# A DRAM copy of the weight slots, written in the first token pass and reloaded in the later three

## The chip, the cores and the metric

The kernel runs on all 8 cores of one Trainium2 chip. Every core runs the same program on its own data: one prompt of 2048 tokens and 16 of the 128 sample rows; the weights are the same on every core, and each core reads them for itself. No core waits for another. The metric is the device time in microseconds (us) of the slowest core.

## The reference

One decoder layer with all its weights. Cut to what matters here (the products with weight matrices are what the change touches):

```python
D_MODEL = 1024; SEQ = 2048; D_FF = 2816; M_HEADS = 4; CONV_W = 3; P_DIM = 256
def swiglu(x, wi, wo):
    g, u = jnp.split(x @ wi, 2, axis=-1)
    return (jax.nn.silu(g) * u) @ wo

def decoder_layer(x, p, C0, n0, m0, conv_buf, ...):
    x = layer_norm(ALPHA * x + 0.5 * swiglu(x, ffn1_wi, ffn1_wo), ln_g[0], ln_b[0])
    z = x @ w_in + b_in            # 9224 columns: q k v o, 8 gate columns, B C h, two merge gates
    ...
    h, C, n, m = mlstm_chunkwise(q, k, v, log_i, log_f, C0, n0, m0)
    hn = head_norm(h, m_norm_g).reshape(Bn, L, M_WIDTH).astype(x.dtype)
    y_a = (hn * jax.nn.sigmoid(z[..., O0:I0])) @ w_a
    pre = z[..., CC0:CH0] * z[..., CH0:GA0]
    conv, new_buf = short_conv(pre, conv_buf, conv_w, conv_b)
    y_b = (z[..., CB0:CC0] * conv) @ w_b
    mix = (jax.nn.sigmoid(z[..., GA0:GB0]) * y_a + jax.nn.sigmoid(z[..., GB0:N_IN]) * y_b) @ w_mix
    x = layer_norm(ALPHA * x + mix, ln_g[1], ln_b[1])
    x = layer_norm(ALPHA * x + 0.5 * swiglu(x, ffn2_wi, ffn2_wo), ln_g[2], ln_b[2])
    x = layer_norm(ALPHA * x + jax.nn.sigmoid(x @ w_pg) * (p @ w_pp), ln_g[3], ln_b[3])
    return x, C, n, m, new_buf
```

Inputs, weights and outputs are float32 in DRAM; the kernel multiplies in bfloat16.

## The kernel before

The prompt is worked through in four passes of 512 tokens (`ps_i` 0 to 3; `PW` = 512), numbered pass 0 to pass 3 here. The activations stay on chip with features on the partitions (`xf` in float32, `xb` in bfloat16). Pass 3 also carries the 16 sample rows, and has a long stage of its own in which one state matrix after the other is loaded and updated (`arena<-sC`).

All weights are loaded again in every pass. They go through a ring of four slots in the on-chip memory (`ring0` to `ring3`), 128 partitions by 4096 bfloat16, 1 MB each. `next_slot()` hands them out in turn, and `wload` fills a slot by one or two DMAs issued from the POOL queue; the DMA casts float32 to bfloat16 on its way. A pass takes 65 slots, in this order:

- 11 for the input matrix of the first feed-forward block (function `ffn`, first loop; two DMAs each, one for the gate columns and one for the up columns, the second with `join=True`), then 8 for its output matrix (22 x 128 pieces a partition)
- layer norm 0 and the gate columns, which need no slot
- 14 of `w_in` with 512 columns each: q, q, k, k, v, v, o, o; then, behind the chunkwise mLSTM stage, C, H, B, C, H, B of the conv branch
- 8 for the merge (two halves each: `w_in` with `w_a`, `w_in` with `w_b`, 256 columns each), 2 of `w_mix`
- layer norm 1, 11 + 8 for the second feed-forward block, layer norm 2, one of `w_pp`, two of `w_pg`, layer norm 3, and the outputs

There is no scheduler: each engine executes its instructions in the order in which the Python code calls for them. `Sched.dma` first makes the issuing queue wait: for the writers of what is read, and for the writers (not with `join`) and the readers of what is written. Then it issues the DMA and adds 16 to the one DMA semaphore of the owning buffer (`d_15` to `d_18` are those of `ring0` to `ring3`). So before the change a load waits only until the matmuls have read the slot's contents of four slots ago (`s_pe_1` counts them), and POOL, which does nothing else, runs up to four slots ahead of TensorE. The matmuls of a slot wait for all of its loads.

Of the kernel before, what the change touches and what calls it, by code (L numbers as in the profile page):

```python
# [7 lines left out]
BF16 = mybir.dt.bfloat16  # L8
# [37 lines left out]
class Sched:  # L46
# [64 lines left out]
            self._new_epoch(e)  # L111
        return tok

    def dma(self, q, out_ap, in_ap, reads=(), writes=(), join=False, **kw):
        deps = []
        for b in reads:
            deps.extend(b.w)
        for b in writes:
            if not join:
                deps.extend(b.w)  # L120
            deps.extend(b.r)
        self._wait(q, deps)
# [34 lines left out]
def build_program(with_samples=True, stage=99, npass=NPASS):  # L157
    nc = bass.Bass("TRN2", target_bir_lowering=False)
    S = Sched(nc)
# [33 lines left out]
    wsrc = Buf("wsrc")  # L193
# [15 lines left out]
    ring = [Buf(f"ring{i}", sb(f"ring{i}", [128, 4096], BF16)) for i in range(4)]  # L209
    ring_i = [0]  # L210

    def next_slot():
        s = ring[ring_i[0] % 4]
        ring_i[0] += 1
        return s

    Cst = Buf("Cst", sb("Cst", [128, 4, 2, 257]))
# [92 lines left out]
        else:  # L310
            S.op(eng, lambda e: e.tensor_copy(out=out, in_=in_), reads=reads, writes=writes)

    def wload(dst_buf, dst_ap, src_ap, join=False):
        S.dma("pool", dst_ap, src_ap, reads=[wsrc], writes=[dst_buf], join=join)

    def wview(dram, c0, ncol):
        return dram.rearrange("(kc p) n -> p kc n", p=128)[:, :, c0:c0 + ncol]
# [17 lines left out]
         reads=[cols], writes=[cols])  # L335
# [59 lines left out]
    def ffn(wi_d, wo_d, ctiles, NT):  # L395
        mark = ar_off[0]
        actb = [carve(f"act{j}", [128, NTM], BF16) for j in range(NJ)]
        sg = [carve(f"sg{i}", [128, NTM]) for i in range(2)]
        k = 0
        for jp in range(NJ // 2):  # L400
            sl = next_slot()
            v = sl.ap.rearrange("p (kc n) -> p kc n", kc=8)
            wload(sl, v[:, :, 0:256], wview(wi_d, jp * 256, 256))
            wload(sl, v[:, :, 256:512], wview(wi_d, DFF + jp * 256, 256), join=True)
            for jj in range(2):
                j = jp * 2 + jj
                for (n0, n) in ctiles:
                    gb_ = nb(); ub_ = nb()
                    for kc in range(8):
                        mm(gb_.ap[:, 0:n], v[:, kc, jj * 128:(jj + 1) * 128], xb[kc].ap[:, n0:n0 + n], kc == 0, kc == 7, [sl, xb[kc]], gb_)  # L410
                    for kc in range(8):
                        mm(ub_.ap[:, 0:n], v[:, kc, 256 + jj * 128:256 + (jj + 1) * 128], xb[kc].ap[:, n0:n0 + n], kc == 0, kc == 7, [sl, xb[kc]], ub_)
                    s_ = sg[k % 2]; k += 1
                    act(s_.ap[:, 0:n], gb_.ap[:, 0:n], AF.Silu, [gb_], [s_])
                    tt(actb[j].ap[:, n0:n0 + n], s_.ap[:, 0:n], ub_.ap[:, 0:n], ALU.mult, [s_, ub_], [actb[j]])
        for dc in range(8):
            sl = next_slot()
            v = sl.ap[:, 0:NJ * 128].rearrange("p (j n) -> p j n", j=NJ)
            wload(sl, v, wo_d.rearrange("(j p) n -> p j n", p=128)[:, :, dc * 128:(dc + 1) * 128])
            for (n0, n) in ctiles:  # L420
                bk = nb()
                for j in range(NJ):
                    mm(bk.ap[:, 0:n], v[:, j, :], actb[j].ap[:, n0:n0 + n], j == 0, j == NJ - 1, [sl, actb[j]], bk)
                stt(xf[dc].ap[:, n0:n0 + n], bk.ap[:, 0:n], 0.5 * IA, xf[dc].ap[:, n0:n0 + n], ALU.mult, ALU.add, [bk, xf[dc]], [xf[dc]])
        arena_reset(mark)

    for ps_i in range(npass):
        last = (ps_i == NPASS - 1)
        use_s = last and with_samples
        NT = PW + (NS if use_s else 0)  # L430
        ctiles = [(0, PW)] + ([(PW, NS)] if use_s else [])
# [50 lines left out]
        if stage >= 3:  # L482
# [3 lines left out]
            kw = carve("kw", [128, 4, 1024], BF16)  # L486
# [44 lines left out]

            for g2 in range(2):
                sl = next_slot(); v = sl.ap.rearrange("p (kc n) -> p kc n", kc=8)
                wload(sl, v, wview(w_in_d, Q0 + g2 * 512, 512))

                def ev_q(ci, ti, nn, bk, g2=g2):
                    c = g2 * 4 + ci
                    act(qT[c].ap[:, nn[0]:nn[0] + nn[1]], bk.ap[:, 0:nn[1]], AF.Identity, [bk, cols], [qT[c]], bias=bcol[:, c:c + 1])
                proj(v, 4, xb, ctiles, sl, ev_q)
# [13 lines left out]
            vTs = carve("vTs", [128, 8, NS])  # L553
            for g2 in range(4):
                sl = next_slot(); v = sl.ap.rearrange("p (kc n) -> p kc n", kc=8)
                wload(sl, v, wview(w_in_d, K0 + g2 * 512, 512))
                if g2 < 2:
                    def ev_k(ci, ti, nn, bk, g2=g2):
                        c = g2 * 4 + ci
# [23 lines left out]
                        act(vTs.ap[:, c, :], bk.ap[:, 0:NS], AF.Identity, [bk, cols], [vTs], bias=bcol[:, 16 + c:17 + c])  # L583
            for g2 in range(2):
                sl = next_slot(); v = sl.ap.rearrange("p (kc n) -> p kc n", kc=8)
                wload(sl, v, wview(w_in_d, O0 + g2 * 512, 512))

                def ev_o(ci, ti, nn, bk, g2=g2):
                    c = g2 * 4 + ci
                    act(sigo[c].ap[:, nn[0]:nn[0] + nn[1]], bk.ap[:, 0:nn[1]], AF.Sigmoid, [bk, cols], [sigo[c]], bias=bcol[:, 24 + c:25 + c])  # L590
                proj(v, 4, xb, ctiles, sl, ev_o)
# [68 lines left out]
            if use_s:  # L660
# [145 lines left out]
            acc = [carve(f"acc{i}", [128, NTM]) for i in range(2)]  # L806
            for g2 in range(2):
                sC_ = next_slot(); vC = sC_.ap.rearrange("p (kc n) -> p kc n", kc=8)
                wload(sC_, vC, wview(w_in_d, CC0 + g2 * 512, 512))
                sH_ = next_slot(); vH = sH_.ap.rearrange("p (kc n) -> p kc n", kc=8)  # L810
                wload(sH_, vH, wview(w_in_d, CH0 + g2 * 512, 512))
                sB_ = next_slot(); vB = sB_.ap.rearrange("p (kc n) -> p kc n", kc=8)
                wload(sB_, vB, wview(w_in_d, CB0 + g2 * 512, 512))
                for ci in range(4):
                    fc = g2 * 4 + ci
                    Cc_ = Cc[fc % 2]; pre_ = pre[fc % 2]; acc_ = acc[fc % 2]
# [218 lines left out]
```

How the kernel before makes its waits and increments, by code:

```python
    def _wait(self, e, deps):  # L68
        best = {}
        for (s, v) in deps:
            k = id(s)
            if k not in best or best[k][1] < v:
                best[k] = (s, v)
        kn = self.known[e]
        for k, (s, v) in best.items():
            if kn.get(k, 0) >= v:
                continue
            self.eng[e].wait_ge(s, v)
            self.nwait[e] += 1
            kn[k] = v
# [1 line left out]
    def op(self, e, fn, reads=(), writes=(), inc=True, skip_own=False):  # L82
        deps = []
        own = self.sem[e]
        for b in reads:
            deps.extend(b.w)
            if b.excl:
                deps.extend(t for t in b.r if t[0] is not own)
        for b in writes:
            deps.extend(b.w)
            deps.extend(b.r)
        if skip_own:
            deps = [d for d in deps if d[0] is not own]
        self._wait(e, deps)
        inst = fn(self.eng[e])
        self.ninst[e] += 1
        if FORCE_INC:
            inc = True
        if inc:
            self.cnt[e] += 1
            inst.then_inc(own, 1)
            tok = (own, self.cnt[e])
        else:
            tok = (own, self.cnt[e] + 1)
        for b in reads:
            b.r.append(tok)
        for b in writes:
            b.w = [tok]
            b.r = []
        if inc and self.cnt[e] >= EPOCH:
            self._new_epoch(e)
        return tok
```

## Time and profile before

| | |
|---|---|
| median of 2 timed runs | 3811.71 us (3749.09 to 3874.32) |
| profiled execution, its own time | 3682.54 us |
| its span on core 0, the slowest | 3681.5 us (other cores 3626.5 to 3666.1) |
| TensorE matmul busy | 2349.1 us, 64% of the span |
| DMA issued from POOL | 249.60 MB in 507856 packets |

The span is the time from the first to the last instruction of one profiled execution, which lies about 1 us under that execution's own time. The two timed runs were made without the profiler. PE is TensorE (matmuls), PEld its weight loads, DVE VectorE, ACT ScalarE, POOL the GpSimd queue that issues the weight DMAs, SP the queue that issues the other DMAs. In the rows further down, L126 is the line in `Sched.dma` that issues every DMA, L282 the one that issues every matmul.

### The profile page before, as it was taken

To read this page: it belongs to the slowest core of one execution; us is meant where nothing else is said; L and a number is where in the kernel's file an instruction comes from. 1 tells how busy PE (TensorE), PEld (TensorE's weight loads), DVE (VectorE), ACT (ScalarE), POOL (GpSimd) and SP (SyncE) were. 2 spreads that over 40 slices of the span, in tenths; PEclk is the share of its full clock that TensorE was granted. 3 is DMA by queue.
4 is the path that set the end of the run, shared out by engine and by line. 5 is a ranking of instruction groups with operands and counts; after the bars stand their busy time and mean duration, and the time that the engine had idled before them with its cause. 6 is when DMAs were issued, how large, how long until landed. Compare 5 with 4: busy or idle time off the path is not lost.

```text
span 3681.5 us, 36495 instructions; the slowest of 8 cores (3626.5 to 3681.5 us)
## 1 busy us (share of the span) xinstructions
PE 2349.1 (64%) x11708; PEld 1109.2 (30%) x11708; DVE 1295.2 (35%) x2571; ACT 899.9 (24%) x1504; POOL 364.1 (10%) x385
## 2 busy tenths in 40 slices
PE   7774497749682879577835977595932222187874
PEld 3332243324231334233322433352411011033432
DVE  2324433251425341523244333424153122234235
ACT  1132212041222221221322121312322222222213
POOL 2100021102000112111000211020000000011110
PEclk9886698869785889788866988697955555588886
DMA  9932298949650689669322979495501222258771
GB/s 150 119 54 38 31 121 97 118 86 117 82 82 0 81 102 130 88 119 122 58 35 32 129 95 111 87 116 74 82 11 38 91 81 79 80 70 115 89 84 37
DMA packets 550253, 306.50 MB, mean 83 GB/s; under 512 B 189044, under 2 KB 544700, under 8 KB 550062
## 3 DMA queue, kind: packets, MB, share of 16 engines
q0 software_dynamic: 507856, 249.60, 55.9%
q1 hardware_dynamic: 42210, 54.55, 4.7%
q8 instruction: 99, 1.62, 0.2%
q14 instruction: 88, 0.72, 0.1%
HBM read 527.28 MB, written 26.49 MB: 150 GB/s over the span
## 4 chain that ended last, share of the span: by engine, by line
PE 55%; DVE 16%; DMA 12%; ACT 9%; issue 7%; DVEq 1%; SPq 0%; ACTq 0%; POOL 0%; POOLq 0%
PE bank L282 53%; DVE arena L297 6%; ACT arena L294 4%; DMA arena<-sC 3%; DMA ring<-w_b 3%; DVE arena L300 2%; PE bank L286 2%; ACT L294 2%; DMA ring<-ffn_wo 2%; ACT xb L294 2%; DMA ring<-w_in 2%; DVE Cst L300 2%; ACT xf L294 1%; DVE arena L385 1%; DMA xin<-x 1%
## 5 line engine op out<-in xcount | busy, mean ns | idle before, releaser
L282 PE MATMUL bank<-xb,ring 128*128 128x512 bf16 (+1 forms) x6464 | 1227.4, 347 | 255.7 <-ACT xb L294 147.1
L282 PEld LDWEIGHTS bank<-xb,ring 128*128 128x128 bf16 x6464 | 548.1, 100 | 917.9 <-issue 358.4
L297 DVE TENSOR_TENSOR arena<-arena,bank 128x512 bf16<-128x512 f32 (+5 forms) x408 | 226.6, 555 | 828.2 <-PE bank L282 700.3
L282 PE MATMUL bank<-arena,ring 128*128 128x512 bf16 (+1 forms) x2720 | 505.8, 340 | 14.2 <-DMA ring<-ffn_wo 12.7
L294 ACT ACTIVATE arena<-bank 128x512 f32<-128x512 f32 (+2 forms) x286 | 145.5, 509 | 1130.3 <-PE bank L282 1119.2
L282 PEld LDWEIGHTS bank<-arena,ring 128*128 128x128 bf16 x2720 | 228.8, 98 | 280.2 <-issue 31.7
L282 PE MATMUL bank<-arena 128*128 128x1 bf16 (+3 forms) x704 | 121.4, 293 | 257.6 <-ACT arena L294 196.9
L126 POOL DMA_DIRECT2D ring<-w_in x88 | 77.3, 878 | 1851.3 <-PE bank L282 1843.6
L126 POOL DMA_DIRECT2D ring<-ffn_wi x176 | 155.1, 890 | 928.1 <-PE bank L282 928.1
L294 ACT ACTIVATE arena<-bank,cols 128x512 f32<-128x512 f32 (+2 forms) x248 | 146.6, 593 | 367.8 <-PE bank L282 349.4
L286 PE MATMUL bank<-cst,arena 128*128 128x128 f32 (+2 forms) x177 | 41.0, 390 | 257.2 <-DVE arena L304 207.9
L282 PE MATMUL bank<-xr,ones_r 128*128 128x512 f32 (+1 forms) x162 | 99.2, 614 | 145.2 <-DVE sq L297 81.4
L294 ACT ACTIVATE arena<-arena 128x256 f32<-128x256 f32 (+4 forms) x170 | 111.1, 654 | 303.0 <-DMA arena<-sC 151.0
L300 DVE SCALAR_TENSOR_TENSOR arena<-bank,arena 128x256 f32<-128x256 f32 (+2 forms) x148 | 73.7, 498 | 314.7 <-PE bank L282 267.3
L300 DVE SCALAR_TENSOR_TENSOR xf<-bank,xf 128x512 f32<-128x512 f32 x120 | 70.6, 588 | 316.1 <-PE bank L282 313.2
L297 DVE TENSOR_TENSOR arena<-arena 128x512 f32<-128x512 f32 (+8 forms) x295 | 152.3, 520 | 68.6 <-ACT arena L294 43.1
L294 ACT ACT_TABLE_LOAD x74 | 94.9, 1283 | 301.3 <-PE bank L282 125.6
L282 PEld LDWEIGHTS bank<-arena 128*128 128x128 bf16 (+1 forms) x704 | 53.5, 117 | 336.5 <-issue 327.2
L282 PE MATMUL bank<-arena,tmp 16*128 16x256 f32 x128 | 76.4, 698 | 108.4 <-DVE arena L304 108.4
L294 ACT ACTIVATE xf<-arena,cols 128x512 f32<-128x512 f32 (+1 forms) x160 | 115.8, 724 | 98.7 <-DVE arena L297 97.2
L300 DVE SCALAR_TENSOR_TENSOR arena<-bank,cols,arena 128x128 bf16<-128x128 f32 (+1 forms) x208 | 85.3, 460 | 138.5 <-PE bank L282 111.5
L282 PE MATMUL bank<-ring,xb 128*128 128x512 bf16 x512 | 121.5, 380 | 0.0
(125 smaller groups left out, 1752.1 us busy)
## 6 DMA issues: line engine op xcount, KB each, us to landing
ring<-ffn_wi POOLq DMA_DIRECT2D x176, 512.0 KB, 10.0
ring<-w_in POOLq DMA_DIRECT2D x56, 1024.0 KB, 9.6
ring<-ffn_wo POOLq DMA_DIRECT2D x64, 704.0 KB, 10.6
ring<-w_in POOLq DMA_DIRECT2D x32, 512.0 KB, 13.7
arena<-sC SPq DMA_DIRECT2D x16, 1024.0 KB, 7.8
Cs<-arena SPq DMA_DIRECT2D x16, 1024.0 KB, 5.3
xin<-x SPq DMA_DIRECT2D x16, 512.0 KB, 5.8
ring<-w_a POOLq DMA_DIRECT2D x16, 512.0 KB, 14.5
```

Source lines behind the costliest of these rows:

```text
L126: inst = self.eng[q].dma_start(out=out_ap, in_=in_ap, **kw)
L282: S.op("pe", lambda e: e.matmul(out_ap, lhsT=lhsT, rhs=rhs, start=start, stop=stop), reads=reads, writes=[wbuf], inc=inc, skip_own=True)
L286: S.op("pe", lambda e: e.transpose(out_ap, in_ap, idn), reads=reads, writes=[wbuf], inc=inc, skip_own=True)
L294: S.op("act", lambda e: e.activation(out=out, in_=in_, func=func, **kw), reads=reads, writes=writes)
L297: S.op(eng, lambda e: e.tensor_tensor(out=out, in0=in0, in1=in1, op=op), reads=reads, writes=writes)
L300: S.op("dve", lambda e: e.scalar_tensor_tensor(out=out, in0=in0, scalar=scalar, in1=in1, op0=op0, op1=op1), reads=reads, writes=writes)
L385: S.op("dve", lambda e: e.reciprocal(out=rstd.ap[:, sl], in_=var.ap[:, sl]), reads=[var], writes=[rstd])
```

## The change

A DRAM tensor `wscr` with 96 places of one slot each is added. In pass 0, each load of a slot or half slot is followed by a store of just what was loaded, now bfloat16 and in the slot's own layout, from the slot to the place `wscr[i]` with the slot's number in the pass. In passes 1 to 3 the same part of the slot is filled from `wscr[i]` instead of from the weight matrix, with no cast. All of it stays on the POOL queue. The store is recorded as a reader of the slot and on the slot's own semaphore (`owner=dst_buf`). The order of the instructions on TensorE, VectorE, ScalarE and SP is the same as before.

```diff
-    def dma(self, q, out_ap, in_ap, reads=(), writes=(), join=False, **kw):
+    def dma(self, q, out_ap, in_ap, reads=(), writes=(), join=False, owner=None, **kw):
...
-        owner = writes[0] if writes else reads[0]
+        if owner is None:
+            owner = writes[0] if writes else reads[0]
...
+    NSL = 96
+    wscr = nc.dram_tensor("wscr", [NSL, 128, 4096], BF16).ap()
+    scr = [Buf(f"scr{i}") for i in range(NSL)]
...
-    def wload(dst_buf, dst_ap, src_ap, join=False):
-        S.dma("pool", dst_ap, src_ap, reads=[wsrc], writes=[dst_buf], join=join)
+    def wload(dst_buf, dst_ap, src_ap, join=False, view=None):
+        if view is None or not USE_SCR:
+            S.dma("pool", dst_ap, src_ap, reads=[wsrc], writes=[dst_buf], join=join)
+            return
+        i = cur_idx[dst_buf.name]
+        if pass_no[0] == 0:
+            S.dma("pool", view(dst_buf.ap), src_ap, reads=[wsrc], writes=[dst_buf], join=join)
+            S.dma("pool", view(wscr[i]), view(dst_buf.ap), reads=[dst_buf], writes=[scr[i]], join=True, owner=dst_buf)
+        else:
+            S.dma("pool", view(dst_buf.ap), view(wscr[i]), reads=[scr[i]], writes=[dst_buf], join=join)
...
-            wload(sl, v[:, :, 0:256], wview(wi_d, jp * 256, 256))
-            wload(sl, v[:, :, 256:512], wview(wi_d, DFF + jp * 256, 256), join=True)
+            wload(sl, None, wview(wi_d, jp * 256, 256), view=lambda a: a.rearrange("p (kc n) -> p kc n", kc=8)[:, :, 0:256])
+            wload(sl, None, wview(wi_d, DFF + jp * 256, 256), join=True, view=lambda a: a.rearrange("p (kc n) -> p kc n", kc=8)[:, :, 256:512])
```

The other calls of `wload` change in the same way, each with the view of its slot. The two places below are on the POOL queue; a name is destination<-source, and the waits behind a row are those that the instruction makes before it is issued.

First, the start of pass 0, the input matrix of the first feed-forward block. Before, two loads a slot:

```order
L126 DMA ring0<-ffn1_wi 128x8x256 x2
L126 DMA ring1<-ffn1_wi 128x8x256 x2
L126 DMA ring2<-ffn1_wi 128x8x256 x2
L126 DMA ring3<-ffn1_wi 128x8x256 x2
L126 DMA ring0<-ffn1_wi 128x8x256 [waits d_15,s_pe_1]
L126 DMA ring0<-ffn1_wi 128x8x256
```

The same place after it:

```order
L128 DMA ring0<-ffn1_wi 128x8x256
L128 DMA wscr<-ring0 1024x1x256 [waits d_15]
L128 DMA ring0<-ffn1_wi 128x8x256 [waits d_15]
L128 DMA wscr<-ring0 1024x1x256 [waits d_15]
L128 DMA ring1<-ffn1_wi 128x8x256
L128 DMA wscr<-ring1 1024x1x256 [waits d_16]
```

A store has moved in behind each load and waits for it; the second load of a slot waits for the first store; the next slot's first load waits for nothing of this slot.

Second, the merge stage of pass 0. Before:

```order
L126 DMA ring0<-w_in 128x8x512 [waits d_15,s_pe_1]
L126 DMA ring1<-w_in 128x8x256 [waits d_16,s_pe_1]
L126 DMA ring1<-w_a 128x8x256
L126 DMA ring2<-w_in 128x8x256 [waits d_17,s_pe_1]
L126 DMA ring2<-w_b 128x8x256
```

After:

```order
L128 DMA ring0<-w_in 128x8x512 [waits d_15,s_pe_1]
L128 DMA wscr<-ring0 128x4096 [waits d_15]
L128 DMA ring1<-w_in 128x8x256 [waits d_16,s_pe_1]
L128 DMA wscr<-ring1 128x2048 [waits d_16]
L128 DMA ring1<-w_a 128x8x256 [waits d_16]
L128 DMA wscr<-ring1 128x2048 [waits d_16]
L128 DMA ring2<-w_in 128x8x256 [waits d_17,s_pe_1]
L128 DMA wscr<-ring2 128x2048 [waits d_17]
L128 DMA ring2<-w_b 128x8x256 [waits d_17]
```

Here too each half slot is loaded, waited for and stored before the next half is asked for, and a full slot is waited for and stored before the next slot's load is issued.

## Rows read from the trace of the kernel before

**Rows 1.** The page: busy time of PE and POOL, and the chain that ended last.

```profile
PE 2349.1 (64%) x11708; PEld 1109.2 (30%) x11708; DVE 1295.2 (35%) x2571; ACT 899.9 (24%) x1504; POOL 364.1 (10%) x385
...
PE 55%; DVE 16%; DMA 12%; ACT 9%; issue 7%; DVEq 1%; SPq 0%; ACTq 0%; POOL 0%; POOLq 0%
```

**Rows 2.** Stages by window: length, busy time by engine, PEclk, DMA share, GB/s.

```profile
34.00:158.00 124.00, 118.58 (x528) 52.25 (x525) 20.58 (x32) 13.13 (x22) 25.64 (x25) 0.96 1.28 134
...
300.00:415.00 115.00, 33.81 (x137) 20.36 (x135) 59.90 (x153) 25.81 (x37) 0.00 (x0) 0.54 0.02 4
...
830.00:947.00 117.00, 115.36 (x528) 51.68 (x528) 21.60 (x32) 14.42 (x23) 25.77 (x26) 0.99 1.16 125
...
1371.00:1489.00 118.00, 115.67 (x528) 51.79 (x528) 20.91 (x31) 15.18 (x25) 26.03 (x26) 0.98 1.17 127
```

**Rows 3.** Waits by engine, whole span: us in total, times, longest us.

```profile
POOL ring L126 <- PE bank L282: 3174.0, 234, 582.3
...
PE bank L282 <- DMA ring<-w_in: 37.5, 7, 10.1
...
PE bank L282 <- DMA ring<-w_b: 13.8, 11, 2.4
...
PE bank L282 <- DMA ring<-ffn_wo: 12.7, 7, 3.9
```

**Rows 4.** The chain in order of time, weight loads in passes 1 to 3.

```profile
927.06 14.18 DMA ring<-ffn_wo
...
1226.08 8.14 DMA ring<-w_in
...
2061.76 18.60 DMA ring<-w_b
...
3312.43 18.33 DMA ring<-w_b
```

**Rows 5.** POOL by timeline in pass 0: start, us, what, idle before it.

```profile
2.58 7.00 POOL L126 DMA_DIRECT2D ring<-ffn_wi  x8
42.78 1.76 POOL L126 DMA_DIRECT2D ring<-ffn_wi  x2 [33.20 <-PE bank L282]
49.69 1.76 POOL L126 DMA_DIRECT2D ring<-ffn_wi  x2 [5.15 <-PE bank L282]
...
126.24 1.34 POOL L126 DMA_DIRECT2D ring<-ffn_wo  x1 [3.55 <-PE bank L282]
131.07 1.34 POOL L126 DMA_DIRECT2D ring<-ffn_wo  x1 [3.48 <-PE bank L282]
```

**Rows 6.** One isolated 1 MB load, issued at 244.30: us to landing; GB/s in 40 slices of 244:253.

```profile
ring<-w_in POOLq DMA_DIRECT2D x1, 1024.0 KB, 8.0
...
GB/s 0 0 0 0 0 0 0 0 46 64 32 59 114 132 187 209 196 214 214 200 182 200 218 200 214 209 209 191 214 205 214 214 205 200 178 14 0 0 0 0
```

**Rows 7.** DMA in 49:51, 2500:2502 and 100:140: packets, MB, mean GB/s.

```profile
DMA packets 643, 0.32 MB, mean 161 GB/s; under 512 B 14, under 2 KB 643, under 8 KB 643
...
DMA packets 1401, 0.36 MB, mean 179 GB/s; under 512 B 1401, under 2 KB 1401, under 8 KB 1401
...
DMA packets 18858, 4.86 MB, mean 121 GB/s; under 512 B 18783, under 2 KB 18855, under 8 KB 18855
```

**Rows 8.** Stores issued by SP, and weight loads of the whole span: KB, us to landing.

```profile
y<-xin SPq DMA_DIRECT2D x1, 512.0 KB, 2.6
...
Cs<-arena SPq DMA_DIRECT2D x16, 1024.0 KB, 5.3
...
ring<-ffn_wi POOLq DMA_DIRECT2D x176, 512.0 KB, 10.0
```

**Rows 9.** Chain and POOL from the conv branch to layer norm 1, pass 0.

```profile
439.25 0.87 POOL L126 DMA_DIRECT2D ring<-w_in  x1 [144.85 <-PE bank L282]
...
441.34 16.13 DMA ring<-w_in
...
475.13 0.87 POOL L126 DMA_DIRECT2D ring<-w_in  x1 [30.67 <-PE bank L282]
...
544.27 12.46 PE L282 MATMUL bank<-arena,ring 128*128 128x512 bf16 x57 [0.23 <-DVE arena L297]
```

**Rows 10.** PE at the feed-forward blocks of pass 0 (start, us, what, idle before).

```profile
140.46 17.21 PE L282 MATMUL bank<-arena,ring 128*128 128x512 bf16 x66 [3.85 <-DMA ring<-ffn_wo]
...
590.17 77.67 PE L282 MATMUL bank<-xb,ring 128*128 128x512 bf16 x352 [21.81 <-ACT xb L294]
...
683.18 9.66 PE L282 MATMUL bank<-arena,ring 128*128 128x512 bf16 x44 [1.09 <-DMA ring<-ffn_wo]
...
708.57 6.59 PE L282 MATMUL bank<-arena,ring 128*128 128x512 bf16 x22 [2.94 <-DMA ring<-ffn_wo]
```

More of the change, by code:

```diff
@@ L29 @@
 DBG = os.environ.get('DBG', '')
+USE_SCR = True
 class Buf:
@@ L210, in build_program @@
     ring_i = [0]
+    NSL = 96
+    wscr = nc.dram_tensor("wscr", [NSL, 128, 4096], BF16).ap()
+    scr = [Buf(f"scr{i}") for i in range(NSL)]
+    slot_idx = [0]
+    cur_idx = {}
+    pass_no = [0]
     def next_slot():
@@ L214, in next_slot @@
         ring_i[0] += 1
+        cur_idx[s.name] = slot_idx[0]
+        slot_idx[0] += 1
+        assert slot_idx[0] <= NSL
         return s
@@ L311, in cp @@
             S.op(eng, lambda e: e.tensor_copy(out=out, in_=in_), reads=reads, writes=writes)
-    def wload(dst_buf, dst_ap, src_ap, join=False):
-        S.dma("pool", dst_ap, src_ap, reads=[wsrc], writes=[dst_buf], join=join)
+    def wload(dst_buf, dst_ap, src_ap, join=False, view=None):
[8 more added lines that the diff above has]
+            S.dma("pool", view(dst_buf.ap), view(wscr[i]), reads=[scr[i]], writes=[dst_buf], join=join)
+    V8 = lambda a: a.rearrange("p (kc n) -> p kc n", kc=8)
     def wview(dram, c0, ncol):
@@ L418, in ffn @@
             v = sl.ap[:, 0:NJ * 128].rearrange("p (j n) -> p j n", j=NJ)
-            wload(sl, v, wo_d.rearrange("(j p) n -> p j n", p=128)[:, :, dc * 128:(dc + 1) * 128])
+            wload(sl, None, wo_d.rearrange("(j p) n -> p j n", p=128)[:, :, dc * 128:(dc + 1) * 128], view=lambda a: a[:, 0:NJ * 128].rearrange("p (j n) -> p j n", j=NJ))
             for (n0, n) in ctiles:
@@ L428, in build_program @@
         last = (ps_i == NPASS - 1)
+        slot_idx[0] = 0
+        pass_no[0] = ps_i
         use_s = last and with_samples
@@ L533, in build_program @@
                 sl = next_slot(); v = sl.ap.rearrange("p (kc n) -> p kc n", kc=8)
-                wload(sl, v, wview(w_in_d, Q0 + g2 * 512, 512))
+                wload(sl, None, wview(w_in_d, Q0 + g2 * 512, 512), view=V8)
                 def ev_q(ci, ti, nn, bk, g2=g2):
@@ L555, in build_program @@
                 sl = next_slot(); v = sl.ap.rearrange("p (kc n) -> p kc n", kc=8)
-                wload(sl, v, wview(w_in_d, K0 + g2 * 512, 512))
+                wload(sl, None, wview(w_in_d, K0 + g2 * 512, 512), view=V8)
                 if g2 < 2:
@@ L585, in build_program @@
                 sl = next_slot(); v = sl.ap.rearrange("p (kc n) -> p kc n", kc=8)
-                wload(sl, v, wview(w_in_d, O0 + g2 * 512, 512))
+                wload(sl, None, wview(w_in_d, O0 + g2 * 512, 512), view=V8)
                 def ev_o(ci, ti, nn, bk, g2=g2):
@@ L808, in build_program @@
                 sC_ = next_slot(); vC = sC_.ap.rearrange("p (kc n) -> p kc n", kc=8)
-                wload(sC_, vC, wview(w_in_d, CC0 + g2 * 512, 512))
+                wload(sC_, None, wview(w_in_d, CC0 + g2 * 512, 512), view=V8)
                 sH_ = next_slot(); vH = sH_.ap.rearrange("p (kc n) -> p kc n", kc=8)
-                wload(sH_, vH, wview(w_in_d, CH0 + g2 * 512, 512))
+                wload(sH_, None, wview(w_in_d, CH0 + g2 * 512, 512), view=V8)
                 sB_ = next_slot(); vB = sB_.ap.rearrange("p (kc n) -> p kc n", kc=8)
-                wload(sB_, vB, wview(w_in_d, CB0 + g2 * 512, 512))
+                wload(sB_, None, wview(w_in_d, CB0 + g2 * 512, 512), view=V8)
                 for ci in range(4):
@@ L849, in build_program @@
                 s1_ = next_slot(); v1 = s1_.ap.rearrange("p (w kc n) -> p w kc n", w=2, kc=8)
-                wload(s1_, v1[:, 0], wview(w_in_d, GA0 + g4 * 256, 256))
-                wload(s1_, v1[:, 1], wview(w_a_d, g4 * 256, 256), join=True)
+                wload(s1_, None, wview(w_in_d, GA0 + g4 * 256, 256), view=lambda a: a.rearrange("p (w kc n) -> p w kc n", w=2, kc=8)[:, 0])
+                wload(s1_, None, wview(w_a_d, g4 * 256, 256), join=True, view=lambda a: a.rearrange("p (w kc n) -> p w kc n", w=2, kc=8)[:, 1])
                 s2_ = next_slot(); v2 = s2_.ap.rearrange("p (w kc n) -> p w kc n", w=2, kc=8)
-                wload(s2_, v2[:, 0], wview(w_in_d, GB0 + g4 * 256, 256))
-                wload(s2_, v2[:, 1], wview(w_b_d, g4 * 256, 256), join=True)
+                wload(s2_, None, wview(w_in_d, GB0 + g4 * 256, 256), view=lambda a: a.rearrange("p (w kc n) -> p w kc n", w=2, kc=8)[:, 0])
+                wload(s2_, None, wview(w_b_d, g4 * 256, 256), join=True, view=lambda a: a.rearrange("p (w kc n) -> p w kc n", w=2, kc=8)[:, 1])
                 for ci in range(2):
@@ L874, in build_program @@
                 sl = next_slot(); v = sl.ap.rearrange("p (kc n) -> p kc n", kc=8)
-                wload(sl, v, wview(w_mix_d, g2 * 512, 512))
+                wload(sl, None, wview(w_mix_d, g2 * 512, 512), view=V8)
                 def ev_m(ci, ti, nn, bk, g2=g2):
@@ L890, in build_program @@
             spp = next_slot(); vpp = spp.ap[:, 0:2048].rearrange("p (kc n) -> p kc n", kc=2)
-            wload(spp, vpp, w_pp_d.rearrange("(kc p) n -> p kc n", p=128))
+            wload(spp, None, w_pp_d.rearrange("(kc p) n -> p kc n", p=128), view=lambda a: a[:, 0:2048].rearrange("p (kc n) -> p kc n", kc=2))
             for g2 in range(2):
                 sl = next_slot(); v = sl.ap.rearrange("p (kc n) -> p kc n", kc=8)
-                wload(sl, v, wview(w_pg_d, g2 * 512, 512))
+                wload(sl, None, wview(w_pg_d, g2 * 512, 512), view=V8)
                 for ci in range(4):
```

## The prediction

> **What bounds the kernel now.** First the page [rows 1]: PE is busy 64% of the span and holds 55% of the chain that ended last; DMA holds 12%. The busy share is an average, so next the stages. The two kinds that hold most weight slots, the feed-forward blocks, are PE at its rate: 115.4 of 117 us and 115.7 of 118 us busy, at 0.98 to 0.99 of the clock, which is the upper of its two levels (2.4 GHz), while the DMA engines are kept full beside it [rows 2]. Only pass 0's first block is 7 us longer. In the mLSTM stage no weights move at all [rows 2].
>
> Then who waits for the loads. PE waits for ring loads 37.5 + 13.8 + 12.7 = 64.0 us in all four passes [rows 3]. The other way round, POOL waits for PE 3174 us [rows 3]: the loads are not late, the slots are. What hides them is the lead of POOL: four slots at the start, and then a new pair of loads every 6.91 us, as fast as PE frees slots [rows 5]. That lead is what the change touches.
>
> **Passes 1 to 3: what a cheaper load can give.** Each load becomes one bfloat16 copy. At most it removes PE's waits for the ring. Taken as three quarters of 64.0 that is 48 us; by the chain, nine pieces of ring loads between 8.14 and 18.60 us lie on it in these passes, 132.6 us in sum [rows 4], but most of a piece has PE working beside it, so this is the outer bound. The reload keeps a lead-in and a landing of its own, so I take 40 us, between 20 and 132. The feed-forward stages give nothing, being PE's. The two halves of an input-matrix slot stay in 512 B pieces, since `wscr` has the slot's layout; 22 of the 65 slots are thus not contiguous, and PE hides them.
>
> **Pass 0: the new order on POOL.** The store reads what the load writes, so POOL waits for the load to land before it issues the store. A second half has the slot's readers as its condition, so it waits for the store to land. Behind those waits stands everything else on POOL, that is, the loads of the slots that are free. The four slots no longer fill in parallel: the period of a slot is the sum of latencies. PE waits for that, and everything waits for PE.
>
> Latencies. A 1 MB load issued with nothing beside it took 8.0 us; while it ran it moved 200 to 218 GB/s, so 5.1 us are data and 2.9 us are issue, lead-in and landing [rows 6].
> - Half an input-matrix slot (0.52 MB, pieces of 512 B): the packets moved at 161 GB/s [rows 7], 3.3 us, plus 2.9 is 6.2; at the rate of rows 6 it would be 5.5. I take 6.0. Bounds are 4.0 (half of the isolated load) and 8.0 (all of it). The 10.0 us of the table [rows 8] has a second load beside it.
> - An output-matrix slot (0.72 MB, pieces of 256 B): 121 to 179 GB/s [rows 7], 4.0 to 6.0 us, plus 2.9, plus 0.5 for the longer issue (1.34 against 0.87 us, [rows 5, 9]): 7.4 to 9.4. I take 8.3.
> - The store of half a slot: no row has one issued by POOL. A store of the same size took 2.6 us, one of 1 MB 5.3 us [rows 8]. In 512 B pieces I take 4.3, for the merge's halves (4 KB pieces) 3.0; bounds 2.6 and 6.0 (as slow as the load).
>
> Periods, with 0.15 us for each of three waits and 0.9 us for the issue of the last store:
> - input-matrix slot: 6.0 + 4.3 + 6.0 + 0.9 + 0.45 = 17.6 us, against 7.06 us of PE (77.67 over 11, [rows 10]).
> - merge slot: 6.0 + 3.0 + 6.0 + 0.9 + 0.45 = 16.4 us.
> - output-matrix slot: 8.3 + 0.15 + 0.9 + 0.6 for the store that runs beside the next load = 10.0 us, against 4.83 us of PE (9.66 over 2, [rows 10]).
>
> *First feed-forward block.* Loads start at 2.6 [rows 5]. The eleventh slot is full at 2.6 + 11 x 17.6 - 0.9 = 195.3; the eighth output slot at 196.3 + 8 x 10.0 - 1.0 = 275.3; its 22 matmuls, at a clock that falls when PE idles (0.54 in a stage with PE busy 34 of 115 us, [rows 2]), take 6.5: 281.8. Before, it ended at 140.46 + 17.21 = 157.7 [rows 10]. **+124 us.**
>
> *Columns of w_in.* One load a slot, period 8.0 + 1.1; PE needs 7 to 16 us for one, and there are the layer norm before and the mLSTM stage of 115 us without loads [rows 2] to fill all four slots. The fifth conv slot was issued at 439.25 and the sixth landed at 441.34 + 16.13 = 457.5 [rows 9], the two sharing the engines. One behind the other they land at 447.3 and 456.6: nothing lost. I put +2 for the whole part. Without that cover it would be some 2 us a slot.
>
> *Merge and w_mix.* From 475.1, when slots come free [rows 9], seven slots are to be filled: full at 475.1 + 7 x 16.4 - 0.9 = 589.0. Then 48 matmuls, the two loads of w_mix one behind the other (607.1) and half the last product: 614.1, against 544.27 + 12.46 = 556.7 [rows 9]. **+57 us.**
>
> *Second block.* Its first load goes out at 608.2, 39 us before layer norm 1 is done (33.5 us, from 556.7 to 590.17), which holds barely two periods of the eleven. Full at 608.2 + 192.7 = 800.9, output slots at 880.9, end at 887.4. Before: 708.57 + 6.59 = 715.2 [rows 10]. That is +172, of which +57 are counted: **+115 us.** The three slots behind it load under layer norm 2.
>
> Sum: 124 + 2 + 57 + 115 = +298 in pass 0, -40 after it, **+258 us**. On the profiled execution, 3682.5, this is 3940, 7.0% more. The median of the two runs shown lies 129 us above the profiled execution. The added time is latency and does not shrink there, so on the median I forecast 3811.7 + 258 = **4070 us**.
>
> **A rule weighed.** The isolated 1 MB load took 8.0 us [rows 6]. The Trainium skill, "DMA: Bandwidth & Descriptors", section on the anatomy of one DMA on the SWDGE path, fits such a DMA as 2.0 us plus its bytes over 436 GB/s, which for 1 MB would be 4.4 us. By that fit, called an estimate here, each half slot would take 3.2 us and the period of an input-matrix slot would be 11. The trace of before disagrees for cast loads (8.0 against 4.4). The first rival is what would follow in this kernel if half slots are that short; its own numbers come from the lower bounds above.
>
> **Rivals.**
> 1. *Short halves.* Loads of half a slot at 4.0 us, stores at 2.6: period 12 for the input slots, 11.5 for the merge, 8 for the output slots. From the sum: 298 - 22 x 5.6 - 7 x 4.9 - 16 x 2.0 = 109; less 40 is +69 us, 3881 on the median, within 2%. For it: nothing else is in flight. Against: 2.9 of the 8.0 us do not shrink with the size [rows 6]. The gate to within 2% is a period of about 12.3. Chance 0.08.
> 2. *Slow stores.* Eight cores write at once and a store takes 6 us or the loads 7: period 21, merge 19.5: 298 + 22 x 3.4 + 7 x 3.1 + 16 = 411, less 30: +381 us, 4193. For it: no row shows a store in 512 B pieces. Chance 0.14, part of my range.
> 3. *Faster.* Pass 0's cover holds, because a store lands while PE is still busy with the slots ahead, and the reloads take all nine pieces off the chain: -132 us, 3680. It decides at a period no longer than PE's 7.06 us. One half load of over 3.5 us already breaks it, and the shortest bound is 4.0. Chance 0.02.
> 4. *The reload is no shorter.* 512 B pieces cost what they cost now and PE hid them anyway: the gain is 0 to 10 instead of 40, so +290, 4102. It lies in the range. Chance 0.15.
>
> The forecast itself has 0.61. **Range:** at an input period of 14 (half loads of 4.8 us, stores of 3.0; merge 12.8, output 9) the sum is 298 - 22 x 3.6 - 7 x 3.6 - 16 x 1.0 - 40 = +138, and on the lower of the two runs shown, 3749.1, that is 3887: the lower end is 3880. The upper is rival 2's with some room, 4220. A measurement of this kernel can tell about 2% from no change. Slower by over 2%: 0.61 + 0.14 + 0.15 = 0.90; within 2%: 0.08; faster: 0.02.
>
> **What the new profile would show.** POOL's timeline in pass 0: input slots 17.6 us apart (13 to 21), output slots 10, where they were 6.9 and 4.8. PE waits for ring loads some 300 us in pass 0, with the clock lower in both feed-forward stages. The first block ends near 282, pass 0 about 298 later than before. In passes 1 to 3 the block stages are as long as now (117 to 118 us), ring waits of PE are under 20 us in sum, and the POOL traffic falls in packets. I am wrong if POOL turns out to run ahead in pass 0, if the half loads land under 4.5 us, or if passes 1 to 3 shorten by much more than 48 us, which would mean that traffic slowed PE or the other queues in a way that the waits do not name.

## The result, and the profile after

The changed kernel is slower: the ratio of its runs to those of the kernel before is 1.0936, 95% interval 1.0903 to 1.097. The medians are 4144.04 us (11 runs, 4019.41 to 4276.31) against 3737.91 us (10 runs, 3670.68 to 3985.48). Part of the runs of either kernel have one die at a lower clock, which pulls both medians up; the ratio leaves them out. In the profiled execution the span grew from 3681.5 to 4018.8 us, +337 where the prediction had +258. Spans are those of the slowest core; over all eight cores the kernel before spreads from 3626.5 to 3681.5 us and the changed one from 4002.8 to 4018.8, and the medians of the cores lie 368 us apart.

The page of the kernel after: span, busy time, and the chain that ended last.

```profile
span 4018.8 us, 36715 instructions; the slowest of 8 cores (4002.8 to 4018.8 us)
...
PE 2410.2 (60%) x11708; PEld 1122.7 (28%) x11708; DVE 1296.0 (32%) x2571; ACT 899.6 (22%) x1504; POOL 356.7 (9%) x480
...
q0 software_dynamic: 182464, 312.00, 32.1%
...
PE 46%; DMA 22%; DVE 14%; ACT 8%; issue 8%; DVEq 1%; ACTq 0%; SPq 0%; POOL 0%; POOLq 0%
```

Against [rows 1] PE's share of the chain fell from 55% to 46%, and DMA's rose from 12% to 22%. The POOL traffic has far fewer packets (182464 against 507856) and takes less of the engines (32% against 56%), with more bytes. So transfers got cheaper in sum and the kernel got slower: what grew is the waiting for them, one at a time.

Where it is waited for (waits by engine: us in total, times, longest):

```profile
POOL ring L128 <- PE bank L294: 2634.2, 181, 585.8
...
POOL wscr L128 <- DMA ring<-ffn_wi: 295.3, 44, 11.9
...
POOL wscr L128 <- DMA ring<-w_in: 202.1, 22, 12.1
PE bank L294 <- DMA ring<-ffn_wi: 199.1, 20, 15.0
...
POOL wscr L128 <- DMA ring<-ffn_wo: 130.9, 16, 9.6
...
POOL ring L128 <- DMA wscr<-ring: 103.9, 29, 4.4
...
PE bank L294 <- DMA ring<-ffn_wo: 57.6, 16, 6.7
...
PE bank L294 <- DMA ring<-wscr: 9.6, 5, 3.7
```

Before, PE never showed a wait for `ffn_wi`; now it waits 199 us for it, all in pass 0, the only pass that loads it. With the smaller waits for `w_b`, `w_a`, `w_in` and `w_mix` (85 us) PE waits 342 us for weight loads in pass 0. The reloads of passes 1 to 3 leave 9.6 us of waits. Of the 64.0 us that stood in all four passes before [rows 3], 37.6 lay in these three.

Two slots of the input matrix in pass 0 on POOL (start, us, what, idle before it and its releaser), then two of the output matrix:

```profile
126.02 0.88 POOL L128 DMA_DIRECT2D ring<-ffn_wi  x1 [3.48 <-DMA wscr<-ring]
132.31 0.86 POOL L128 DMA_DIRECT2D wscr<-ring  x1 [5.41 <-DMA ring<-ffn_wi]
133.10 0.95 POOL L128 DMA_DIRECT2D ring<-ffn_wi  x1
141.11 0.86 POOL L128 DMA_DIRECT2D wscr<-ring  x1 [7.07 <-DMA ring<-ffn_wi]
145.44 0.88 POOL L128 DMA_DIRECT2D ring<-ffn_wi  x1 [3.46 <-DMA wscr<-ring]
152.12 0.86 POOL L128 DMA_DIRECT2D wscr<-ring  x1 [5.80 <-DMA ring<-ffn_wi]
...
301.30 0.56 POOL L128 DMA_DIRECT2D wscr<-ring  x1 [7.55 <-DMA ring<-ffn_wo]
301.85 1.35 POOL L128 DMA_DIRECT2D ring<-ffn_wo  x1
310.66 0.56 POOL L128 DMA_DIRECT2D wscr<-ring  x1 [7.46 <-DMA ring<-ffn_wo]
```

Here the whole result can be read. The series is load, store, load, store, and its period is 19.4 us (126.02 to 145.44) where it was 6.91 [rows 5]. Its parts, each from its own issue to that of the instruction that waited for it: the half load issued with nothing beside it holds the queue for 6.3 us (126.02 to 132.31), the half load issued right behind a store for 8.0 (133.10 to 141.11), the store for 4.3 (141.11 to 145.44). The landings themselves come earlier, after 5.5, 7.5 and 3.8 us; between a landing and the next issue lie 0.5 to 0.8 us.

The stage of [rows 2] that was 34:158 before, in the kernel after (length, busy time by engine, granted clock, DMA share, GB/s):

```profile
34.00:158.00 124.00, 56.16 (x199) 21.89 (x198) 8.94 (x13) 7.16 (x12) 20.85 (x24) 0.72 0.62 103
```

PE is busy for less than half of the stretch, at a granted clock of 0.72 where it was 0.96. DMA share fell from 1.28 to 0.62: neither of the two is kept busy. In 40 slices of 60:110 the DMA engines of the changed kernel fall idle over and over (busy share in tenths):

```profile
DMA  7009401994059599402910499105979950192049
```

The milestones, by the first matmuls of each layer norm and of the next pass's inputs (PE's timeline of both kernels, us):

| | before | after | added in the part | forecast |
|---|---|---|---|---|
| layer norm 0 of pass 0 | 159.8 | 317.2 | +157.5 | +124 |
| layer norm 1 (w_in, mLSTM, conv, merge) | 558.8 | 801.4 | +85.1 | +59 |
| layer norm 2 (second block) | 717.2 | 1102.5 | +142.7 | +115 |
| inputs of pass 1 | 816.9 | 1202.9 | +0.8 | 0 |
| end | 3681.5 | 4018.8 | -48.7 | -40 |

The last line needs care. Core 0, the slowest of the kernel before, has the longest stretch behind pass 0 of its eight cores (2864.6 us, the others 2829 to 2853). By the medians of the cores pass 0 loses 392 us and the passes behind it gain 22 (2837.5 to 2815.8). The gain is there on every core, since the changed kernel's eight stretches lie between 2805 and 2820, but 49 is its size on the slowest core alone.

### The profile page after: what moved, and what is told of

Same layout as the page of the kernel before. It is cut to its first block, busy times and chain, and to the rows that moved or that the text cites. A ratio compares the mean times of both kernels' runs of the same rounds, so it can differ in the third digit from the quotient of the medians.

```text
span 4018.8 us, 36715 instructions; the slowest of 8 cores (4002.8 to 4018.8 us)
## 1 busy us (share of the span) xinstructions
PE 2410.2 (60%) x11708; PEld 1122.7 (28%) x11708; DVE 1296.0 (32%) x2571; ACT 899.6 (22%) x1504; POOL 356.7 (9%) x480
## 3 DMA queue, kind: packets, MB, share of 16 engines
q0 software_dynamic: 182464, 312.00, 32.1%
## 4 chain that ended last, share of the span: by engine, by line
PE 46%; DMA 22%; DVE 14%; ACT 8%; issue 8%; DVEq 1%; ACTq 0%; SPq 0%; POOL 0%; POOLq 0%
PE bank L294 45%; DMA ring<-ffn_wi 8%; DVE arena L309 5%; DMA ring<-ffn_wo 4%; ACT arena L306 3%; DMA arena<-sC 3%; DMA wscr<-ring 3%; DVE arena L312 2%; DMA ring<-w_in 2%; PE bank L298 2%; ACT L306 2%; DVE Cst L312 1%; ACT xb L306 1%; ACT xf L306 1%; DVE arena L407 1%
## 5 line engine op out<-in xcount | busy, mean ns | idle before, releaser
L294 PE MATMUL bank<-xb,ring 128*128 128x512 bf16 (+1 forms) x6464 | 1267.3, 354 | 490.4 <-DMA ring<-ffn_wi 199.1
L294 PE MATMUL bank<-arena,ring 128*128 128x512 bf16 (+1 forms) x2720 | 526.4, 348 | 64.6 <-DMA ring<-ffn_wo 57.6
L128 POOL DMA_DIRECT2D ring<-wscr x285 | 197.5, 696 | 2557.8 <-PE bank L294 2496.0
L128 POOL DMA_DIRECT2D wscr<-ring x95 | 67.1, 706 | 719.7 <-DMA ring<-ffn_wi 295.3
```

Source lines behind the costliest of these rows:

```text
L294: S.op("pe", lambda e: e.matmul(out_ap, lhsT=lhsT, rhs=rhs, start=start, stop=stop), reads=reads, writes=[wbuf], inc=inc, skip_own=True)
```

## The experiments

Each is an edit of the changed kernel. Passes 1 to 3 gain 49 us and pass 0 loses 386; the runs ask whether the two are separate, what the 386 are made of, and what is left of them when the queue is mended.

**Stores only.** In passes 1 to 3, the loads come from the weight matrices again.

```diff
-        if pass_no[0] == 0:
+        if pass_no[0] > 0:
+            S.dma("pool", view(dst_buf.ap), src_ap, reads=[wsrc], writes=[dst_buf], join=join)
+        elif pass_no[0] == 0:
```

> Pass 0 as in the changed kernel, stores included; passes 1 to 3 load and cast from the weight matrices as in the kernel before. Theory (the loss is all in pass 0's serial order on POOL, the gain all in the later passes): pass 1's first slot is freed at 1224 us as in the changed kernel, and from there to the end the stretch is as long as in the kernel before (2843 us), so the span is about 4066 us, 47 more than the changed kernel's 4019. Rival (the scratch traffic or the reloads slow something later, and pass 0 costs less or more than its 385): the stretch behind pass 0 is not 2843 within 6 us.

Span 4062.8 us, 44 more than the changed kernel. Pass 1's inputs start at 1207.7; from there to the end it takes 2855 us, against 2865 in the kernel before from the same point. That is 10 us apart, more than the 6 allowed: in pass 2 the stretch from the gates to layer norm 1 took 360.2 us here and 369.4 in the kernel before, and in pass 1 the two had 360.8 and 360.9. Such stretches differ by that much from core to core of one run too: from pass 1's inputs to the end the eight cores take 2829 to 2865 us in the kernel before, 2832 to 2855 here, and 2805 to 2820 in the changed kernel. The first two overlap and the third lies below both. The loss lies in pass 0 and the gain behind it.

**Tiny stores.** The same with stores of 16 elements of each partition: all the waits, hardly a byte. The scratch is not filled, and nothing reads it.

```diff
-            S.dma("pool", view(wscr[i]), view(dst_buf.ap), reads=[dst_buf], writes=[scr[i]], join=True, owner=dst_buf)
+            S.dma("pool", view(wscr[i])[:, 0:1, 0:16], view(dst_buf.ap)[:, 0:1, 0:16], reads=[dst_buf], writes=[scr[i]], join=True, owner=dst_buf)
```

> As the kernel with stores and no reload, but each store carries only 16 elements of each partition, with the same waits ahead of it and behind it; the scratch copy is left unfilled and nobody reads it. Theory (latencies in series set the period; a store of any size costs some 2 us and its wait): input slots 16.3 us apart where they are 19.8 now (a store of 2.2 in place of 4.35, and the load behind it at 6.3 in place of 7.6 to 8.5), pass 0's loss about 270 us in place of 385, span about 3950. Rival (the store's traffic is what costs): input slots back near 7 to 10 us apart, loss under 60, span under 3750.

Span 3936.3 us; pass 1's inputs start at 1063.1, a loss of 246. POOL's timeline (columns as above):

```profile
149.30 0.88 POOL L128 DMA_DIRECT2D ring<-ffn_wi  x1 [1.68 <-DMA wscr<-ring]
155.74 0.57 POOL L128 DMA_DIRECT2D wscr<-ring  x1 [5.56 <-DMA ring<-ffn_wi]
156.30 0.89 POOL L128 DMA_DIRECT2D ring<-ffn_wi  x1
162.72 0.57 POOL L128 DMA_DIRECT2D wscr<-ring  x1 [5.53 <-DMA ring<-ffn_wi]
164.98 0.88 POOL L128 DMA_DIRECT2D ring<-ffn_wi  x1 [1.69 <-DMA wscr<-ring]
```

The period is 15.7 us. Both half loads now hold the queue for 6.4 us, the one behind a store too, and a store of almost nothing for 2.26 (162.72 to 164.98). So 246 of the 386 us come from the waits alone, with no store traffic to speak of. The rest, 140, is the stores' bytes: in the input slots, 2.1 us in the store and 1.6 in the load beside it.

**Load both halves, then store.** The first of the versions that hold the stores back in a list and issue them later; `D` is the distance in slots.

```diff
-            S.dma("pool", view(wscr[i]), view(dst_buf.ap), reads=[dst_buf], writes=[scr[i]], join=True, owner=dst_buf)
+            pend.append((slot_idx[0], dst_buf, view, i))
...
     def next_slot():
+        flush(slot_idx[0] - (D - 1))     # issues the held stores up to that slot; D = 1 here
```

> Both halves of a slot are loaded without a wait between them, and the stores of the slot are issued behind them, before the next slot's load; reloads in passes 1 to 3 as in the changed kernel. Theory: the period of an input slot is one pair of loads (10 us), two store issues (1.8) and what the stores add to the next loads (1.5 to 2), about 13.5 us in place of 19.8; of a merge slot about 13.5 in place of 18.2; single-load slots unchanged. Loss of pass 0 about 210, gain of the later passes 48, span about 3850, ratio 1.045. Rival (traffic): no change against the changed kernel's 4019.

Ratio 1.0518 (1.0479 to 1.0558), span 3850.0; the loss in pass 0 is 216.5 us. Issuing both halves together removes the waits between them, for the first half's landing and for that of its store, and takes away 170 us. The input slots came 15.5 us apart in the middle of the first block and 13.9 at its end, where 13.5 was said.

**Store three slots later** (`D = 3`).

> The store of a slot is issued just before the load of the slot three further on, when it has long landed; same bytes, same pieces, same reloads. Theory (serial waits are the loss): POOL runs ahead again; what is left is the DMA engines' own time, which the input matrix's stage of pass 0 has little of to spare (their share is already over 1.1): input slots 7 to 9.5 us apart, loss of pass 0 30 to 110 us, less 48 of gain: span 3665 to 3745, ratio 0.995 to 1.02. Rival (traffic to DRAM is the loss, wherever its place in the queue): loss of pass 0 over 200, span over 3830.

Ratio 1.0153 (1.0127 to 1.0178), span 3721.7; pass 0 loses 90.1 us. The rival is out: the same bytes to the same places cost 386 us in one order and 90 in the other. But the input slots still come some 10 us apart, and PE's own time is 7:

```profile
83.09 1.78 POOL L128 DMA_DIRECT2D ring<-ffn_wi  x2 [6.99 <-DMA wscr<-ring]
84.86 1.80 POOL L128 DMA_DIRECT2D wscr<-ring  x2
93.32 1.79 POOL L128 DMA_DIRECT2D ring<-ffn_wi  x2 [6.65 <-DMA wscr<-ring]
...
34.00:158.00 124.00, 98.10 (x428) 42.50 (x434) 17.39 (x26) 13.14 (x22) 39.03 (x43) 0.97 1.19 204
```

There are two readings. The load waits for the store out of its slot, issued one slot earlier: a series again. Or the engines are full (share 1.19, 204 GB/s where the kernel before moved 134). The next three runs were made for that.

**One store for the whole slot** (`D = 3`; by its address pattern 128 rows of 8 KB in place of 2048 pieces of 512 B).

```diff
+            if pend and pend[0][0] == n_:
+                pend.pop(0); v_ = lambda a: a
```

> The deferred version with one store of the whole slot (128 rows of 8 KB) in place of two half stores (for the input matrix 2 x 1024 pieces of 512 B); same bytes, same reloads. Theory A (the deferred version's 90 us in pass 0 are the DMA engines' time, which goes by pieces): the first block, 33 us longer than before the change in the deferred version, is 10 to 15 us longer; pass 0 loses 50 to 60 in place of 90; span about 3685. Theory B (they go by bytes): within 8 us of the deferred version's 3722.

Ratio 1.0159 (1.011 to 1.0208), span 3725.1: no difference. That does not rule theory A out, because the edit took away few pieces. In the trace of the changed kernel a half store of the input matrix does not move in pieces of 512 B. Here is one with nothing beside it (142:145), then the deferred version and this one in 60:110:

```profile
DMA packets 145, 0.53 MB, mean 178 GB/s; under 512 B 16, under 2 KB 16, under 8 KB 144
...
DMA packets 12081, 10.66 MB, mean 213 GB/s; under 512 B 328, under 2 KB 10791, under 8 KB 12078
...
DMA packets 10997, 10.39 MB, mean 208 GB/s; under 512 B 238, under 2 KB 10363, under 8 KB 10363
```

The store's half megabyte is 128 packets of 4 KB. The small packets, over 10000 in either version, are those of the cast loads, which are the same in both. What is shown is only that stores in rows of 8 KB are no better than stores in packets of 4 KB.

**Store two slots later** (`D = 2`), with half stores and with whole stores.

> The store of a slot is issued two slots later in place of three (before the load of the slot two further on); nothing else differs from the deferred version. Theory S (what is left of the loss in that version is again a series on POOL: the load that refills a slot waits for the store out of it, issued only one slot earlier, 275 us of such waits in its trace): with one more slot of time the stores have landed, input slots come 7.5 to 8.5 us apart in place of 9.7, pass 0 loses 40 to 60 us in place of 90, span 3670 to 3695. Theory T (the remaining loss is traffic, the engines being full at a share of 1.19): within 8 us of 3722.

> As the version with two slots of delay, with one store of the whole slot in place of two half stores. Theory S: a shorter POOL issue (0.6 in place of 1.8 us) and 128 rows of 8 KB in place of 2048 pieces of 512 B now show, since no landing is waited for: 10 to 20 us less than the version with half stores. Theory T (bytes are what counts): the same as that version within 8 us.

Ratios 1.0187 (1.0096 to 1.0277) and 1.0208 (1.0049 to 1.0366), spans 3742.3 and 3734.4. Theory S failed in both. Theory T held for the second, which lies 8 us from the first, and by the slowest core not for the first, which lies 20 us above the version with three slots of delay where 8 were allowed; the medians of the eight cores are the same in those two (3716.4 and 3716.6). POOL's timeline of the first, its stage, and the busy share of its DMA engines in 40 slices of 60:110:

```profile
94.55 0.86 POOL L128 DMA_DIRECT2D wscr<-ring  x1 [6.24 <-DMA ring<-ffn_wi]
95.65 0.86 POOL L128 DMA_DIRECT2D wscr<-ring  x1 [0.23 <-issue]
96.43 1.85 POOL L128 DMA_DIRECT2D ring<-ffn_wi  x2
104.58 1.75 POOL L128 DMA_DIRECT2D wscr<-ring  x2 [6.30 <-DMA ring<-ffn_wi]
106.15 1.95 POOL L128 DMA_DIRECT2D ring<-ffn_wi  x2
...
34.00:158.00 124.00, 100.48 (x408) 42.14 (x414) 17.13 (x25) 13.13 (x22) 39.26 (x44) 0.91 1.17 194
...
DMA  9999999999999999999999999999999999999999
```

The wait has changed its name, from the store to the load, and kept its length: 6.3 us a slot, period 9.7. The four deferred versions moved 194 to 204 GB/s at a DMA share of 1.17 to 1.19 in this stretch. A slot now means 1 MB in and 1 MB out, 2.1 MB in some 10 us, whichever DMA POOL waits for. A series would leave gaps, as in the same row of the changed kernel; here no slice is idle, and a half load takes 15 us to land (median of 60:110), with other transfers in flight, where it takes 5.7 alone. So in this stretch the engines are full, and the place of the wait is not the cause. There was no room for the stores: in the next run, which stages nothing in this stage, the loads alone hold a share of 1.28 (135 GB/s), as before the change, and layer norm 0 begins at 159.4 us, as before the change. Whether a store costs by its bytes or by its packets stays open.

**Staging only the conv branch, the merge and w_mix** (`D = 3`, 16 slots of 65).

```diff
-        if view is None or not USE_SCR:
+        if view is None or not (27 <= cur_idx[dst_buf.name] <= 42):
```

> The store of a slot three slots later, as in the deferred version, but only for the 16 slots of the conv branch, the merge and w_mix; the feed-forward, q, k, v, o, w_pp and w_pg slots are loaded and cast from the weight matrices in every pass, as before the change. Theory (only conv and merge gain in passes 1 to 3, by 11, 22 and 9 us, and each staged stage pays for its store traffic in pass 0, 27 us there): -43 + 27, span about 3665, ratio 0.992 to 1.000. Rival (the reloads of the feed-forward slots are worth something too): ratio over 1.00, since that is then given up.

Ratio 0.9983 (0.9957 to 1.001), span 3661.2: no change that can be told. Gates to layer norm 1 took 347.6 and 350.5 us in passes 1 and 2, as in the changed kernel (349.6, 347.7) and below the kernel before (360.9, 369.4; by the median of its cores 357.6, 358.7). So most of the gain of the later passes is here: by the medians of the cores everything behind pass 0 takes 2822.7 us, with 2815.8 in the changed kernel and 2837.5 before. It is paid for in pass 0, 25.5 us.

**Casting ahead, DRAM to DRAM, in the mLSTM stage.** No store from a slot. In pass 0, POOL issues 20 DMAs from the weight matrices into the scratch for the last two conv slots, the merge and w_mix, behind the fourth conv load. All four passes then load these 12 slots from the scratch.

```diff
+        for i, view, src_ap in jobs:      # slots 31 to 42, in the order in which they are used
+            S.dma("pool", view(wscr[i]), src_ap, reads=[wsrc], writes=[scr[i]], join=True)
...
+                if ps_i == 0 and g2 == 1:
+                    precast()
                 sH_ = next_slot(); vH = sH_.ap.rearrange("p (kc n) -> p kc n", kc=8)
```

> No store from a slot at all. In pass 0, behind the fourth load of the conv branch, POOL issues 20 DMAs from the weight matrices to the scratch tensor, DRAM to DRAM with the cast, for the last two conv slots, the eight merge slots and the two of w_mix; they run in the mLSTM stage, in which the weight queue is otherwise empty for 115 us. All four passes load these 12 slots from the scratch; all other slots are as before the change. Theory (the gain is short reloads in conv and merge; the cost is traffic where PE needs loads): 12 MB fit in the 115 us at over 105 GB/s, pass 0 gains about 12 us, the later ones 43, span about 3627, ratio 0.982 to 0.990. Rival (a cast from DRAM to DRAM is much slower than to the on-chip memory): the conv branch of pass 0 starts its second half late, by 50 us or more, ratio over 1.00.

Ratio 0.9888 (0.9849 to 0.9926), span 3626.1: faster than both kernels, than the one before by 1.1%, a small difference whose interval lies clear of 1. POOL's timeline around the stage, then all DMA from 280 to 420:

```profile
286.85 2.62 POOL L128 DMA_DIRECT2D wscr<-w_in  x3
...
337.64 0.84 POOL L128 DMA_DIRECT2D wscr<-w_mix  x1 [6.47 <-issue]
433.52 0.56 POOL L128 DMA_DIRECT2D ring<-wscr  x1 [95.04 <-PE bank L294]
...
DMA packets 22895, 14.76 MB, mean 105 GB/s; under 512 B 353, under 2 KB 22889, under 8 KB 22889
...
wscr<-w_mix POOLq DMA_DIRECT2D x2, 1024.0 KB, 76.8
```

The conv branch's fifth slot is asked for at 433.52, when PE frees it, and not for want of its data. The last of the 12 MB landed about 414 (337.64 + 76.8) us, 19 ahead. Pass 0 is 22.9 us shorter than before, pass 1 7.7, pass 2 17.4, pass 3 7.4, again from slowest core to slowest core; by the medians of the cores it is 12.1, 4.1, 5.0 and 4.9.

## Why the prediction was right, point by point

The direction, the mechanism and the range held; the size was too small by a quarter (+7.0% forecast, +9.4% by the ratio).

- *The bound, and who hides it.* Right. The feed-forward blocks were PE's, the four-slot lead hid the loads, and its loss puts PE behind DMA in pass 0 and nowhere else.
- *A period that is a sum of latencies.* Right, and shown: tiny stores with the same waits keep 246 of the 386 us; the same traffic without the waits leaves 90.
- *The period of an input slot*, 17.6 us forecast, 19.0 to 20.7 measured, 19.8 on average. **This is the term that was mis-sized.** I priced both half loads as isolated, though the last store of each slot is in flight when the next slot's first load is issued; I charged 0.6 us for that in the output slots and nothing here. To its landing, a half load takes 5.7 us alone and 7.7 beside the store (medians of pass 0). The other parts came out right in their sum, partly by luck: the load alone (6.0 said, 5.7 measured) and the store (4.3 said, 3.8 measured) were a little too long, and the time from a landing to the next issue was much too short (0.15 said, some 0.55 measured). In all it is 2.2 us a slot, 48 us on 22 slots. The first two slots of the program were slower still (27.5 and 24.0 us, beside the input loads), another 12.
- *The same omission* in the single-load slots, and a base that was too low: a 1 MB load with a store beside it took 11.5 us to land, not 8.0 (the sixth conv slot, issued at 607.96; the store behind it went out at 620.06). But the fifth, issued at 597.13 with nothing beside it, already took 9.7. The 8.0 us of [rows 6] is one load on one core; in the same trace the load at that place, also alone, took 10.5 us on core 4 and 11.0 on core 7. Hence w_in, merge and w_mix at +85 in place of +59; a merge slot took 18.2 us and not 16.4 (639.01 to 766.21 for seven), and the two loads of w_mix 25 and not 18.
- *The output slots*, 10.0 forecast: 9.9 in the first block (231.73 to 311.22), 10.5 in the second (1012.73 to 1096.48).
- *The gain behind pass 0*, -40: it was -48.7 on the slowest cores and -22 by the medians of the cores, so that the forecast came close is partly luck. PE's waits for the ring in these passes fell by 28 us (37.6 to 9.6), not by 48; three quarters of 64.0 had pass 0's waits in it. The outer bound of 132.6 from the chain was of no use as a value: most of each piece had PE working beside it.
- *Rivals.* Short halves: no, 5.7 us and not 4.0. Slow stores: its sum came closest (+381 against +337). Of its two reasons the first was wrong, since a store lands after 3.8 us and not 6; the second, half loads of 7 us, is near what they took on average, 5.7 alone and 7.7 beside a store. Faster: no, the period is 19.8 us and PE's is 7.06. The reload no shorter: no, a half slot lands in 5.6 us where it took 10.0 (medians, mostly with the other half beside it). Its premise, and mine, that the halves of a slot stay in pieces of 512 B in the scratch, was wrong as well: with two halves reloaded (1224:1230) the trace counts 288 packets, 256 of them of 4 KB.
- *The rule weighed.* The fit of the Trainium skill, "DMA: Bandwidth & Descriptors", would have given, by estimate, 3.2 us for a half load. The trace says 5.7, so for the loads of this kernel it does not hold. They differ from the copies in two things, the cast and the packets of 512 B, and no run separates the two. For copies without a cast the fit is near: 4.4 us by the fit for 1 MB, and 5.1 in the row below.
- *The new profile.* As said: POOL's periods, the lower clock, block stages of passes 1 to 3 unchanged, under 20 us of ring waits there (9.6), fewer packets, and 342 us of PE's ring waits in pass 0 (some 300 said). Not as said: the end of the first block at 315, not 282.

## What to carry to other kernels

A store of freshly loaded data, on the queue that prefetches, turns the prefetch into a series; put it behind later loads, and count for every load what else is in flight when it is issued. Take the price of a load from several cores and places, not from one row. A profile in which the queue mostly waits for the consumer (here 3174 us) says that cheaper loads will buy little (here 22 to 49 us), and that the queue's order is what must not be touched. Where data are to be converted once and reused, do it in a stage whose DMA engines are idle, straight from source to copy: staging every slot in the consumer's path cost pass 0 386 us and deferred 90, and staging the 12 slots that matter in the idle stage cost it nothing.

## What the runs showed of the hardware

The changed kernel's issues (destination<-source, count, KB each, median us to landing):

```profile
ring<-wscr POOLq DMA_DIRECT2D x183, 512.0 KB, 5.6
ring<-wscr POOLq DMA_DIRECT2D x54, 1024.0 KB, 5.1
ring<-wscr POOLq DMA_DIRECT2D x48, 704.0 KB, 4.4
wscr<-ring POOLq DMA_DIRECT2D x61, 512.0 KB, 3.9
```

- A reload of a bfloat16 slot of 1 MB lands in 5.1 us, where a cast load of 1 MB issued alone took 7.9 to 11.0, depending on the core (w_in loads at 238 to 270 us of the kernel before).
- A store in flight lengthens a cast load of 0.5 MB from 5.7 to 7.7 us and one of 1 MB from 9.7 to 11.5, to landing, though the store itself needs only 4 to 5 and lands first. With stores of 16 elements a partition the half loads take 5.9 us in either place. I had not expected more than a fraction of a microsecond.
- Between a landing and the next issue of the queue that waited for it lie 0.5 to 0.8 us (landing at 140.56, next issue at 141.11).
- A half slot that stands on chip in pieces of 512 B is stored, and reloaded, in packets of 4 KB; its cast load moves in packets of 512 B (1024 of them in 127:132).
- With loads and stores mixed, the core moved 194 to 204 GB/s at a DMA share near 1.2, the same for stores in packets of 4 KB and in rows of 8 KB.
- A cast from DRAM to DRAM ran at 106 to 107 GB/s on each of the eight cores at once (345:400, nothing else moving), with a DMA share of 1.11 to 1.17. The 105 GB/s above has two slot loads and an idle end in it.
